# Normalisation sums, h scalings, gate logits and down weights reordered in an eight-core decoder trunk

### Which function is being tuned?

```python
for l in range(DEPTH):
    x = x + 0.5 * swiglu(rms_norm(x, norm_ffn1_g[l]), ffn1_w_gate[l], ffn1_w_up[l], ffn1_w_down[l])
    x = x + hybrid_mixer(rms_norm(x, norm_mix_g[l]), ...)
    x = x + 0.5 * swiglu(rms_norm(x, norm_ffn2_g[l]), ffn2_w_gate[l], ffn2_w_up[l], ffn2_w_down[l])
return rms_norm(x, final_norm_g)

def swiglu(h, w_gate, w_up, w_down):
    return (jax.nn.silu(h @ w_gate) * (h @ w_up)) @ w_down

def hybrid_mixer(h, ...):
    a_val, a_gate, b_gate, c_gate, b_x, p_in, gate_logits = jnp.split(h @ w_in, _SPLITS, axis=-1)
    a = causal_depthwise_conv(a_val * jax.nn.sigmoid(a_gate), conv_dw) + conv_b    # width 31
    y_a = jax.nn.silu(layer_norm(a, conv_ln_g, conv_ln_b)) @ w_pa
    y_b = (b_gate * causal_depthwise_conv(c_gate * b_x, short_dw)) @ w_pb          # width 3
    p = multiscale_causal_pool(p_in)                                               # windows 2, 4, 8, 16
    y_c = (p @ pool_w (per group) * pool_scale) @ w_pc
    g = jax.nn.sigmoid(gate_logits)          # three gates for each channel
    return (g0 * y_a + g1 * y_b + g2 * y_c) @ w_o
```

### Which lines change?

- `stat(carry, 1)` stands one gate/up step later in F, two chunks later in M1, and behind the first eight gate chunks in M2. An F stage after an M1 that loaded a new x also takes that norm's tt = 1 as carried.
- In M1 the projections of tt = 0 all come before those of tt = 1, and the pooling matmuls come last.
- The eight scalings of a half are given in twos behind four x updates, or in two groups of four. The taps of the wide convolution are spread so that they leave those places free.
- In M2 the gate logits of block j stand ahead of the branch outputs of block j - 1; the tanh results go by turns to two buffers, the second on the memory of the convolution's input. The LayerNorm sums are asked for after block 1's first and third chunks; its VectorE part goes before the carried scalings.
- A down-weight unit holds all 11 row blocks for one block of 128 output columns: 8 units of 1408 columns for a group instead of 6 of 2048. Each slot is given back as its output block ends.
- At the start, x (tt = 0) is loaded first in four pieces, with one weight unit; two more units follow its sums, then x (tt = 1), then the other five.

```diff
-            units += [("wd", l, which, tuple(fs[i:i + 2])) for i in range(0, len(fs), 2)]
+            units += [("wd", l, which, tuple(fs), d) for d in range(KC)]
...
+N_FIRST = 6
...
-def carried(i):
-
-    return norm_after(STAGES[i - 1]) if i and STAGES[i - 1][0] != M1 else None
...
+def carried(i):
+
+    if not i:
+        return norm_of(STAGES[0])
+    return fresh(i - 1) if STAGES[i - 1][0] == M1 else norm_after(STAGES[i - 1])
+
+
+def carry_at(i):
+
+    return 1 if i else 2
...
     if g == 0 and carried(i) == norm_of(STAGES[i]):
-        nfb = 5
-    if g == 0 and i == 0:
-        nfb = 6
+        nfb = N_FIRST if i else 4
...
-        weight = ([2.76] * N_ACT + [1.68] * (NT * KC)) * 2 * len(self.stages)
+        weight = []
+        for i in self.stages:
+            first = [2.7] * N_ACT
+            if carried(i) is not None:
+                first[2:4] = [0.0, 0.0]
+            weight += first + [1.65] * (NT * KC) + [2.7] * N_ACT
+            weight += [1.65] * (KC + 3) + [0.0] * 4 + [1.65]
...
-        tg_v = R3[:, 0:3 * 2 * TT].rearrange("p (i r t) -> p i r t", i=3, r=2)
+        a_v = a_flat[:, :].rearrange("p (c t) -> p c t", c=4)
+        tgs = [v[:, 0:3 * 2 * TT].rearrange("p (i r t) -> p i r t", i=3, r=2) for v in (R3, a_flat)]
...
-                        if g == 0 and i == 0 and k == 3:
-                            stat(nk, 1)
-                        if g == 0 and k == 0 and carry is not None:
+                        if g == 0 and k == carry_at(i) and carry is not None:
...
                             stat(carry, 1)
-                                loaded(wds[f // 2])
                                 if d == 0:
                                     e.wait_ge(cnt["act"].sem, cnt["act"].at(i, g, f, tt))
-                                mm = e.matmul(ps[:, b, :], wslot(wds[f // 2], (f % 2) * 1024 + d * 128),
+                                mm = e.matmul(ps[:, b, :], wslot(wds[d], f * 128),
                                               act_v[:, f, tsl(tt)], start=(f == 0), stop=(f == len(grp) - 1))
...
-                    for n in wds:
-                        used[n] = ("wd", (i, g, NT - 1, KC - 1))
+                    for d, n in enumerate(wds):
+                        used[n] = ("wd", (i, g, NT - 1, d))
...
+                first = [next_unit(i, "win") for _ in range(5)]
+                for tt in range(NT):
+                    for c in range(2):
+                        chunk(first[0], c, tt, "u", m, c, tt)
+                    for j in range(4):
+                        chunk(first[1 + j], 0, tt, "aga", m, j, tt)
+                        chunk(first[1 + j], 1, tt, "aa", m, j, tt)
+                        if tt == 0 and j == 0 and carry is not None:
+                            stat(carry, 1)
...
                 if new is not None:
                     stat(new, 0)
...
-                if new is not None:
-                    stat(new, 1)
...
-                for j in range(KC):
-                    na = next_unit(i, "p2a")
-                    nb = next_unit(i, "p2b")
+                na, nb = [None] * KC, [None] * KC
+
+                def gates(j):
+                    na[j] = next_unit(i, "p2a")
+                    nb[j] = next_unit(i, "p2b")
                     for tt in range(NT):
-                        for k, (n, off) in enumerate(((na, 0), (na, 1024), (nb, 0))):
+                        for k, (n, off) in enumerate(((na[j], 0), (na[j], 1024), (nb[j], 0))):
                             b = take("tg", m, j, tt, k)
                             mm = with_h(s, nk, n, off, tt, b)
                             mm.then_inc(cnt["tgmm"].sem, cnt["tgmm"].mark(m, j, tt, k))
-                        if j == 0 and tt == 0 and carry is not None:
-                            stat(carry, 1)
-                    if j == 0 and not bh.inside(LN_MM):
-                        ln_mm(m)
+                            if j == 1 and tt == 0 and k == 1 and carry is not None:
+                                stat(carry, 1)
+                            if j == 1 and not bh.inside(LN_MM):
+                                if tt == 0 and k == 0:
+                                    ln_mm(m, 0)
+                                if tt == 0 and k == 2:
+                                    ln_mm(m, 1)
+                    used[na[j]] = ("tgmm", (m, j, NT - 1, 1))
...
+                gates(0)
+                for j in range(1, KC):
+                    gates(j)
+                    ys(j - 1)
+                ys(KC - 1)
...
-                        if tt == 1 and d == 2:
+                        if tt == 1 and d == 1:
                             stat(norm_after(st), 0)
...
+                            if j == 1 and tt == 0 and k == 0:
+                                e.wait_ge(cnt["conv"].sem, cnt["conv"].at(m, 3, CW - 1))
+                            if j > 1:
+                                e.wait_ge(cnt["mg"].sem, cnt["mg"].at(m, j - 2, tt))
...
-                        if g == 0 and i == 0 and k == 3:
-                            apply(nk, 1)
-                        if g == 0 and k == 1 and carry is not None:
-                            apply(carry, 1)
+                        if g == 0 and k == carry_at(i) + 1 and carry is not None:
+                            apply(carry, 1, 0, 4 if i else 8)
+                        if g == 0 and i and k == carry_at(i) + 2 and carry is not None:
+                            apply(carry, 1, 4, 8)
...
-                            if g == 1 and tt == 1 and d == 3:
-                                apply(nxt, 0)
+                            if g == 1 and tt == 1 and 3 <= d < 7:
+                                apply(nxt, 0, 2 * (d - 3), 2 * (d - 2))
...
-                if carry is not None:
-                    apply(carry, 1)
...
                 value(0, 0)
+                value(1, 0)
+                if carry is not None:
+                    apply(carry, 1, 0, 4)
+                value(2, 0)
+                if carry is not None:
+                    apply(carry, 1, 4, 8)
+                value(3, 0)
...
-                if new is not None:
-                    apply(new, 1)
...
-                if carry is not None:
-                    apply(carry, 1)
...
                 if not bh.inside(LN_A1):
                     ln_apply(m, 1)
+                if carry is not None:
+                    apply(carry, 1)
...
-                        if tt == 1 and d == 4:
-                            apply(nxt, 0)
+                        if tt == 1 and d >= 4:
+                            apply(nxt, 0, 2 * (d - 4), 2 * (d - 3))
...
+                            if tt == NT - 1:
+                                issue()
...
-                    for _ in range((len(grp) + 1) // 2):
-                        issue()
...
-            e.dma_start(out=poolw[:, :, :], in_=poolw_d).then_inc(cnt["poolw"].sem, cnt["poolw"].mark())
-            for n in range(NS):
-                issue()
+                        if tt == NT - 1 and d % 2:
+                            issue()
+
+            issue()
             for c in range(KC):
                 add_square(norm_of(STAGES[0]), 0, c)
+            issue()
+            issue()
+            e.dma_start(out=poolw[:, :, :], in_=poolw_d).then_inc(cnt["poolw"].sem, cnt["poolw"].mark())
+            for c in range(KC):
+                add_square(norm_of(STAGES[0]), 1, c)
+            for n in range(3, NS):
+                issue()
...
-            for c in range(KC):
-                e.dma_start(out=x[:, c, tsl(0)], in_=xT[0, :, c, tsl(0)]).then_inc(cnt["x0"].sem, cnt["x0"].mark(0, c))
+            def first_load(tt):
+                for c in range(0, KC, 2):
+                    e.dma_start(out=x[:, c:c + 2, tsl(tt)], in_=xT[0, :, c:c + 2, tsl(tt)]).then_inc(
+                        first_sem[tt][c // 2], 16)
+
+            first_load(0)
             e.dma_start(out=params[:, :], in_=params_d).then_inc(cnt["params"].sem, cnt["params"].mark())
             e.dma_start(out=consts[:, :], in_=consts_d).then_inc(cnt["consts"].sem, cnt["consts"].mark())
-            load(0, 1)
+            e.wait_ge(slot_sem[1], 16)
+            first_load(1)
```

More of the change, by code:

```diff
@@ L359, in build_program @@
                for nm in SEMS}
+        first_sem = [[es.enter_context(nc.semaphore("s_first%d_%d" % (tt, c))) for c in range(KC // 2)]
+                     for tt in range(NT)]
         slot_sem = [es.enter_context(nc.semaphore("s_ring%d" % i)) for i in range(NS)]
@@ L402, in stat, with ln_mm @@
                          start=True, stop=True).then_inc(cnt["stat"].sem, cnt["stat"].mark(nk, tt))
[L404 to L411, removed]
+            def ln_mm(m, tt):
+                for name, free in (("lns", "lnm"), ("lnvs", "lnv")):
+                    b = take(free, m, tt)
+                    e.wait_ge(cnt[name].sem, cnt[name].at(m, tt, 3))
+                    e.matmul(ps[:, b, :], ones[:, :].bitcast(F32R),
```

(42 more changed lines are left out.)

173 lines of the change are left out of this document (70 added, 103 removed).

### Where does the old version spend its time?

How to read it: one execution, slowest core, us unless ns; L and a number is a source line. 1 busy time by engine, 2 the same in 40 slices (tenths; PEclk the granted TensorE clock), 3 DMA queues, 4 the chain that set the end, 5 groups by cost and what they waited for, 6 DMA issues and landing times.

```text
span 5759.1 us, 71632 instructions; the slowest of 8 cores (5667.1 to 5759.1 us)
## 1 busy us (share of the span) xinstructions
PE 5424.9 (94%) x24184; PEld 2410.4 (42%) x24184; DVE 3308.0 (57%) x4037; ACT 1319.8 (23%) x2071; POOL 1069.4 (19%) x1261
## 2 busy tenths in 40 slices
PE   6989899999999999979899798999999999999898
PEld 2434344444444444434344343444444444444343
DVE  2277745654566644268742687566546674589532
ACT  2121321213212132121321213212222122321321
POOL 1121210212102121121210312102121121212111
PEclk9989888989999999989999899999999999999999
DMA  5454533346534564454544545444464444643633
GB/s 101 80 111 73 114 63 59 63 67 113 104 66 75 90 135 73 70 118 80 119 74 79 111 80 119 73 65 85 81 135 71 78 76 77 125 81 66 132 63 85
DMA packets 161406, 508.28 MB, mean 88 GB/s; under 512 B 13344, under 2 KB 13600, under 8 KB 161056
## 3 DMA queue, kind: packets, MB, share of 16 engines
q0 software_dynamic: 110736, 402.83, 41.7%
q1 hardware_dynamic: 50320, 100.86, 6.1%
HBM read 856.09 MB, written 50.33 MB: 157 GB/s over the span
## 4 chain that ended last, share of the span: by engine, by line
PE 84%; DVE 6%; DMA 3%; issue 3%; POOL 2%; ACT 1%; SPq 0%; POOLq 0%; DVEq 0%; ACTq 0%
PE ps L419 59%; PE ps L452 18%; PE ps L538 4%; PE ps L551 3%; DVE h L747 3%; POOL acc L1068 2%; DVE co L759 2%; DMA x<-xT 1%; DMA ring<-wstream 1%; POOL accr L1068 1%; DVE x L743 1%; DMA params_sb<-params 1%; ACT sc L576 0%; PE ps L401 0%; DMA yT<-x 0%
## 5 line engine op out<-in xcount | busy, mean ns | idle before, releaser
L419 PE MATMUL ps<-h,ring 128*128 128x512 bf16 x16384 | 3707.6, 389 | 37.2 <-DVE h L747 23.3
L419 PEld LDWEIGHTS ps<-h,ring 128*128 128x128 bf16 x16384 | 1632.0, 100 | 2087.8 <-issue 403.9
L759 DVE SCALAR_TENSOR_TENSOR co<-a,params_sb,co 128x1024 f32<-128x1024 f32 x960 | 1274.6, 1328 | 21.7 <-DVE co L759 0.9
L452 PE MATMUL ps<-R,ring 128*128 128x512 bf16 x5632 | 1240.2, 383 | 0.0
L1052 POOL DMA_DIRECT2D ring<-wstream x768 | 408.0, 538 | 3850.0 <-PE ps L419 2969.7
L807 DVE TENSOR_TENSOR R<-sc,ps 128x512 bf16<-128x512 f32 x704 | 483.4, 687 | 1096.3 <-PE ps L419 1039.0
L637 ACT ACTIVATE sc<-ps 128x512 f32<-128x512 f32 x704 | 419.2, 597 | 2453.9 <-PE ps L419 2448.2
L452 PEld LDWEIGHTS ps<-R,ring 128*128 128x128 bf16 x5632 | 553.6, 99 | 677.4 <-issue 58.6
L820 DVE SCALAR_TENSOR_TENSOR x<-ps,x 128x512 f32<-128x512 f32 x512 | 351.1, 689 | 444.7 <-PE ps L452 444.5
L1002 DVE SCALAR_TENSOR_TENSOR R<-R,ps 128x512 f32<-128x512 f32 x384 | 240.6, 682 | 436.8 <-PE ps L538 436.8
L576 ACT ACTIVATE sc<-x 128x512 f32<-128x512 f32 x448 | 276.1, 628 | 742.9 <-DVE x L820 497.8
(11 more groups left out here) (71 smaller groups left out, 1528.5 us busy)
## 6 DMA issues: line engine op xcount, KB each, us to landing
ring<-wstream POOLq DMA_DIRECT2D x768, 512.0 KB, 6.2
xs<-x SPq DMA_DIRECT2D x16, 2048.0 KB, 13.2
x<-xs SPq DMA_DIRECT2D x16, 2048.0 KB, 15.8
yT<-x SPq DMA_DIRECT2D x8, 2048.0 KB, 9.5
x<-xT SPq DMA_DIRECT2D x7, 2048.0 KB, 18.3
x<-xT SPq DMA_DIRECT2D x8, 256.0 KB, 14.9
params_sb<-params SPq DMA_DIRECT2D x1, 172.0 KB, 29.3
poolw_sb<-poolw POOLq DMA_DIRECT2D x1, 128.0 KB, 6.1
```

The costliest lines, as they stand in the source:

```text
L419: mm = e.matmul(ps[:, b, :], wslot(n, c0 + kc * 128), hs[s][:, kc, tsl(tt)], start=(kc == 0), stop=(kc == KC - 1))
L452: mm = e.matmul(ps[:, b, :], wslot(wds[f // 2], (f % 2) * 1024 + d * 128), act_v[:, f, tsl(tt)], start=(f == 0), stop=(f == len(grp) - 1))
L759: op = e.scalar_tensor_tensor(out=co_v[:, j, :], in0=a_v[:, j, k:k + T], scalar=w, in1=co_v[:, j, :], op0=ALU.mult, op1=ALU.add)
```

### How fast was the old version?

| what | value |
|---|---|
| time, 3 runs | 5737.8, 5797.2 (median), 5813.1 us |
| profiled execution | 5760.7 us; span of its slowest core 5759.1 us |
| spans of the eight cores | 5667.1 to 5759.1 us |
| granted TensorE clock, mean by core | 0.954 to 0.970 of full speed |
| TensorE busy | 5424.9 us (94%), 24184 matmuls |
| VectorE busy | 3308.0 us (57%) |
| ScalarE busy | 1319.8 us (23%) |
| GpSimd busy | 1069.4 us (19%) |
| one scaling x -> h (VectorE) | 886 ns |
| one x update from PSUM (VectorE) | 689 ns |
| one GpSimd add of squares | 1363 ns |
| one weight unit of 512 KB, issue to landing | 6.2 us |

### What happened to the run time?

Faster: a run takes 4.5% less time than it did.

| | before | after |
|---|---|---|
| median of 10 runs | 5805.2 us | 5542.6 us |
| runs within 2% of the fastest | 7 of 10, 5708.2 to 5814.3 us | 5 of 10, 5473.1 to 5478.4 us |
| ratio of the runs compared | | 0.955, 95% interval 0.951 to 0.959 |
| profiled execution, its eight spans | 5760.7 us, 5667.1 to 5759.1 | 5477.2 us, 5459.3 to 5475.7 |
| TensorE idle, median of the cores | 327.2 us | 178.8 us |

The account below looks back on a forecast made before the run. The prediction took TensorE to bound the kernel, busy for 5424.9 of 5759.1 us. Terms of 140 + 45 + 12 - 32 = 165 us, plus perhaps 10 us of clock, took 5797.2 to 5622 us, range 5540 to 5710.

Parts of the forecast that it names:

- TensorE's waits as the only thing to win: Whole kernel: the change can only win from the 334 us in which TensorE stands idle, and from the clock.
- Norm sums, 140 us: TensorE's waits for sums of squares: asking one step later and spreading the scalings removes about 140 of 165 us.
- The LayerNorm in M2, 45 us: M2's 58.0 us wait for the LayerNorm: 48 more gate matmuls ahead and earlier VectorE work remove about 45 us.
- The start, 12 us net: Kernel start: TensorE begins some 20 us earlier but then waits for its fourth weight unit, net 12 us gained.
- New waits at M2's end, 32 us: End of M2: VectorE work behind the last branch blocks and later scalings cost 4 us in each of 8 M2.
- The clock, 10 us: TensorE's granted clock, 0.90 in one gapless stretch and 1.00 in another: some lost behind gaps returns, perhaps 10 us.

### Why was the prediction right in direction and in idle time, and too small in the clock?

**What caused the gain.** The changed kernel took 0.955 of the time (0.951 to 0.959): 5473.1 to 5478.4 us in its five shortest executions, against 5708.2 to 5814.3 in the seven shortest of ten before. TensorE bounds both. Its waits at the borders of the stages went: idle time fell from 327 to 179 us (medians of the cores), mainly the waits for the sum of squares of a norm, 213.0 to 51.4 us on core 0. With them went slow matmuls right behind the gaps, some 30 us. These two are 3.3 of the 4.5 points. The rest is stretches at a granted clock of 0.81 in the executions of the kernel before, and it is not shown that the change removed them. On core 0 idle time fell by 153.9 us and busy time for the same 24184 matmuls by 136.6; on core 7 by 134.0 and 57.5.

**The forecast of 175 us less: near, but taken off a time with a lowered clock.** The prediction took 165 us of idle time and 10 of clock off 5797.2 and came to 5622. Executions this long of the kernel before have stretches at 0.81 (the one profiled, 5760.7 us, had up to 612 us of them on a core): where all eight cores had a mean clock of 0.973 or more, on another chip, the kernel before took 5661.0 and 5661.2 us, and the changed kernel's 5475 is 186 us less. The range, 5540 to 5710 us, began 62 us above the longest of those five. That it takes in the median of all ten, 5542.6 us, is luck: the other five had a die at a mean clock of 0.89 to 0.96 and pulled it up.

**TensorE's waits as the only thing to win: right.** The sum without the clock was 140 + 45 + 12 - 32 = 165 us of idle time; 148 us went by the medians and 154 on core 0.

**Norm sums, 140 us: right in size, half right in reason.** The prediction let 140 of 165 us of these waits go. On core 0 the waits other than the start's went from 164.7 to 31.0 us (51.4 less the first, 20.4). The prediction credited mostly the later place of the request. Runs showed two causes that overlap: with the sums asked for as early as before the kernel took 32 us more (also 32 of idle time), with the scalings in one piece 24 us more of idle time, with both 110 us more of time (89 of idle). Part of it is M1 itself: with the old M1 stages in the changed kernel the time rose by 79 us, and the three M1 stages that load a new x took 63 us more; in the changed kernel their second norm half is left to the F stage behind. The prediction had not looked at those apart.

**The LayerNorm in M2, 45 us: too large.** With gate matmuls of the next block ahead of the first branch outputs the wait for the LayerNorm's output fell from 58.0 to 3.8 us, but the gates put ahead of it waited 24.8 us for PSUM banks, because ScalarE does its tanh behind the LayerNorm's activations. With M2's order put back the kernel took only 12 us more.

**The start, 12 us net: right for the idle time, half of it in the time.** With x loaded first the first projection began at 23.71 us instead of 51.56 on core 0, then TensorE waited 7.39 us for the other half's sum and 5.65 us for a weight unit. Up to the end of the first F stage it stood idle for 39.0 us instead of 51.6, 12.6 less, but the stage ended at 278.8 us instead of 284.9, only 6.1 earlier: the mean clock over the first 100 us was 0.88 instead of 1.00.

**New waits at M2's end, 32 us: too large.** The prediction set 4 us against each M2. The output projection waited 18.9 us over eight stages. Waits for h went from 23.3 to 19.0 us. A new one was not foreseen: 33.7 us at and right behind the end of M1, its longest, 7.4 us each, at the three M1 that load a new x, where the short convolution on VectorE ran together with GpSimd's adds.

**The clock, 10 us: the step that failed.** The prediction expected 10 us of busy time back behind gaps. It was 57 us on core 7 and 137 us on core 0, and two things are in it. The first is shown: behind a gap of some 5 us TensorE ran at the lower level for a few microseconds. Windows of core 7 before, around a wait of 5.30 us that ended at 4289.73 us (columns: length, busy times with instructions, granted clock, DMA):

```profile
4290.00:4292.00 2.00, 2.00 (x5) 0.62 (x5) 0.00 (x0) 1.31 (x2) 1.69 (x4) 0.50 0.67 68
4292.00:4294.00 2.00, 2.00 (x9) 0.88 (x8) 1.87 (x3) 0.50 (x2) 0.00 (x0) 0.81 1.02 203
4294.00:4296.00 2.00, 2.00 (x11) 0.88 (x10) 2.00 (x4) 0.71 (x2) 0.31 (x1) 1.00 1.11 223
```

and the same stage after:

```profile
4115.00:4170.00 55.00, 55.00 (x256) 24.93 (x255) 44.26 (x60) 16.41 (x24) 10.92 (x15) 1.00 0.53 92
```

The clock was at 0.50, the 1.2 GHz level, right behind the gap, and at 1.00, 2.4 GHz, 4 us later; the 0.81 of the window between is a mean of the two. So a gap costs more than its length: the stage with a wait of 5.3 us took 63.4 us and the same stage without it 56.4. Of 7 us, 5.3 are the wait. In all this was 23 to 42 us by core, 27 on core 0 and 28 on core 7: what is left of the fall in busy time without the stretches at 0.81. It is some 30 us where the prediction had 10. The run with the early requests and the one-piece scalings put back agrees: 89 us more of idle time brought 30 us more of busy time, with no core at 0.81. The Trainium skill, "TensorE: Matmul & The Clock Gate", Part 1 (the HAM clock gate), has the array's clock gated to one of these two levels by how busy TensorE has been; the rows at 0.50 and 1.00 agree.

The second is measured but not explained: stretches at 0.81 of the full clock, without a gap. On core 7 before one lasted from 793 to 955 us and held 616 matmuls, where at 465 in 100 us some 750 fit: 29 us lost. Core 0 of the same execution had 612 us of them between 343 and 1325 us, and lost 109. They are 109 of core 0's 137 us and 29 of core 7's 57. The prediction took the 0.90 that core 0 shows from 400 to 600 us for clock lost behind gaps; it was the end of such a stretch, 0.81 up to 505 us and 1.00 from there. These bounds and sums are from the trace's own record of the granted clock.

The profile after has none, and its eight spans lie within 17 us, but that does not show that the change removed them. In five of its ten executions the changed kernel had a die at a mean clock of 0.89 to 0.96, and took 5606.8 to 5992.1 us. More gaps did not bring the stretches every time: with the early requests and the one-piece scalings put back TensorE stood idle for 268 us and in the profile no core was at 0.81, though in two of four executions a die had a lowered clock. The kernel before was seldom free: on three other chips 2 of its 25 executions had all eight cores at a mean clock of 0.973 or more, and these took 5661 us. The 186 us from there to the changed kernel fit 148 us of idle time and the slow matmuls behind gaps. So about 3.3 of the 4.5 points are the gaps that went and the matmuls behind them; why the kernel before had the stretches so often, and whether the change has a part in it, stays open.

**The down weights: not priced, and a guard rather than a source.** The prediction gave the new down-weight units, one for each block of output columns, no term. Alone on the kernel before they won nothing (ratio 1.005, 1.001 to 1.010). But in the changed kernel, with the old units put back, TensorE waited up to 99.7 us for weights instead of 5.7, and the time rose by some 117 us. M2 now wants the units of two blocks within its first 10 us and M1 five units at once; the old units held six slots of eight until their group's last matmul, the new ones give each slot back as its block ends. That the early return is what counts is argued: the run put back the shape of the units with it. The new M1 alone on the kernel before took 5611 us, 50 less than the kernel before where that had its highest mean clocks (5661), and it paid up to 33.9 us in waits for weights.

### What carries over to other kernels?

Price a gap of TensorE by what the clock costs behind it as well as by its length: here 5.3 us of waiting cost 7 us. Before a forecast starts from a measured time, look whether that time holds stretches at a lower clock; here they cost one core 109 us. Where a wait is cut from two sides (ask later, deliver sooner), price the two together, since each alone takes most of it. And when the order of work pulls loads closer together, look at how long each ring slot is held: a transfer layout that is worth nothing in the old order can be worth 2% in the new one.

### What did the runs show of the hardware?

VectorE's operations with two inputs in SBUF took 1.8 to 2 times as long while GpSimd added from SBUF. VectorE and GpSimd on core 6 after, in an M1 stage:

```profile
2350.67 1.60 DVE L994 SCALAR_TENSOR_TENSOR R<-R,params_sb 128x512 f32<-128x512 f32 x2
2352.20 1.28 DVE L793 SCALAR_TENSOR_TENSOR co<-a,params_sb,co 128x1024 f32<-128x1024 f32 x1
...
2358.46 3.25 DVE L994 SCALAR_TENSOR_TENSOR R<-R,params_sb 128x512 f32<-128x512 f32 x2
2361.62 2.28 DVE L793 SCALAR_TENSOR_TENSOR co<-a,params_sb,co 128x1024 f32<-128x1024 f32 x1
```
```profile
2359.62 8.49 POOL L1107 TENSOR_TENSOR acc<-acc,sc 128x512 f32<-128x512 f32 x5
```

Two steps of the short convolution went from 1.60 to 3.25 us and one tap from 1.28 to 2.28 us under the adds, while the product that has one input from PSUM kept its 0.67 us. The adds of the new x fall on this place in M1 now, and TensorE waited 5.97 us behind it:

```profile
2364.75 3.57 PE L437 MATMUL ps<-h,ring 128*128 128x512 bf16 x8 [5.97 <-DVE sbb L1002]
```

The Trainium skill, "SBUF — State Buffer", section "Who interferes with whom", says that a VectorE instruction with two SBUF inputs contends with a GpSimd instruction that reads SBUF; the trace agrees. An experiment with the adds elsewhere and all else the same was not made; with the old M1 stages put back no wait for these products was left.

Also unexpected: beside 0.50 and 1.00 a third level of the granted clock, 0.81, steady over some 120 to 160 us of unbroken matmuls at a time, for 612 us in all on core 0 and 162 us on core 7 of the same execution. In the profile before each such stretch began behind a wait, within 7 us of the clock's return to 1.00 or straight from 0.50. It was not always so: with the scalings in one piece cores 2 and 3 went to 0.81 at 5342 us, in unbroken work.
